# Moving the gated RMS finalisation of a Mamba-2 group into the forward scan of the next group

**Profiler page.** How to read it: one execution, slowest core, us unless ns; L and a number is a source line. 1 busy time by engine, 2 the same in 40 slices (tenths; PEclk the granted TensorE clock), 3 DMA queues, 4 the chain that set the end, 5 groups by cost and what they waited for, 6 DMA issues and landing times.

```text
span 12601.7 us, 165949 instructions; the slowest of 8 cores (12555.7 to 12601.7 us)
## 1 busy us (share of the span) xinstructions
PE 7239.9 (57%) x40673; PEld 4066.9 (32%) x40912; DVE 4823.1 (38%) x11863; ACT 5323.2 (42%) x13005; POOL 2486.7 (20%) x3544
## 2 busy tenths in 40 slices
PE   3445666665344566666645456666664545666666
PEld 2223344332222333433222233343322223334332
DVE  1334444513234444441223344445122344454513
ACT  3663444421466344442146634444214663444421
POOL 2111122212211112221221111222122111122212
PEclk8656666677666566667766566656776655665677
DMA  3000000024100000002310000000242000000022
GB/s 60 7 7 4 6 6 5 2 32 70 51 7 4 4 6 6 6 3 30 67 53 7 6 4 6 6 6 3 28 71 52 7 4 4 6 6 6 3 28 59
DMA packets 446032, 236.55 MB, mean 19 GB/s; under 512 B 408368, under 2 KB 416688, under 8 KB 445104
## 3 DMA queue, kind: packets, MB, share of 16 engines
q0 software_dynamic: 412992, 109.34, 9.0%
q1 hardware_dynamic: 32112, 116.58, 2.6%
HBM read 298.49 MB, written 36.70 MB: 27 GB/s over the span
## 4 chain that ended last, share of the span: by engine, by line
PE 39%; DVE 20%; ACT 17%; issue 12%; DMA 5%; POOL 5%; DVEq 1%; ACTq 1%; POOLq 0%; SPq 0%
DVE big L157 19%; PE PA L157 15%; ACT big L157 13%; PE PC L157 11%; PE PB L157 7%; POOL big L157 5%; PE PD L157 4%; ACT L157 4%; DMA wbuf<-w_in 2%; PE PT L157 2%; DMA big<-w_out 2%; DMA wbuf<-w_mod 1%; DVEq L153 1%; ACTq L153 1%; DVE ybT L157 0%
## 5 line engine op out<-in xcount | busy, mean ns | idle before, releaser
L157 POOL TENSOR_TENSOR big<-big 128x128 bf16<-128x128 f32 (+6 forms) x2846 | 1974.9, 694 | 5870.4 <-ACT big L157 2746.1
L157 PE MATMUL PA<-hT,wbuf 128*128 128x512 bf16 (+1 forms) x9812 | 2440.2, 412 | 954.2 <-DMA wbuf<-w_in 535.7
L157 PEld LDWEIGHTS PA<-hT,wbuf 128*128 128x128 bf16 x9984 | 1150.0, 118 | 2190.6 <-issue 1709.4
L157 PE MATMUL PC<-big 128*64 128x128 bf16 (+2 forms) x6885 | 1314.8, 306 | 733.5 <-DVE big L157 626.6
L157 DVE TENSOR_TENSOR big<-big 128x256 bf16<-128x256 bf16 (+4 forms) x2338 | 1108.8, 479 | 1240.3 <-ACT big L157 619.5
L157 ACT ACTIVATE big<-big 128x128 bf16<-128x128 f32 (+8 forms) x2988 | 1319.0, 458 | 508.9 <-DVE big L157 463.8
L157 ACT ACT_TABLE_LOAD x747 | 958.4, 1283 | 1185.2 <-PE PA L157 899.6
L157 DVE TENSOR_TENSOR big<-PA,big 128x128 bf16<-128x128 f32 x2304 | 665.5, 289 | 1574.7 <-ACT big L157 1569.5
L157 PE MATMUL PT<-identB,big 128*128 128x128 bf16 x2016 | 297.0, 299 | 1609.4 <-DVE big L157 1307.6
L157 PE MATMUL PA<-big 64*128 64x128 bf16 (+2 forms) x2240 | 639.9, 289 | 803.4 <-DVE big L157 478.2
L157 PE MATMUL PB<-cstB,big 128*128 128x128 bf16 x6144 | 1076.6, 302 | 0.0
(11 more groups left out here) (78 smaller groups left out, 8591.5 us busy)
## 6 DMA issues: line engine op xcount, KB each, us to landing
wbuf<-w_in POOLq DMA_DIRECT2D x240, 256.0 KB, 4.9
big<-xres SPq DMA_DIRECT2D x106, 512.0 KB, 3.4
xres<-big SPq DMA_DIRECT2D x54, 512.0 KB, 2.6
wbuf<-w_mod POOLq DMA_DIRECT2D x96, 256.0 KB, 7.1
big<-x SPq DMA_DIRECT2D x32, 512.0 KB, 3.5
big<-w_out POOLq DMA_DIRECT2D x64, 128.0 KB, 2.9
big<-w_proj_b POOLq DMA_DIRECT2D x32, 256.0 KB, 5.9
out<-big SPq DMA_DIRECT2D x16, 512.0 KB, 2.6
```

Source lines behind the costliest of these rows:

```text
L157: ins = getattr(e, name)(*a, **k)
```

**Old kernel.**

| | us |
|---|---|
| time, median of 2 runs (12498.24 to 12498.64) | 12498.44 |
| the profiled execution, its own time | 12603.27 |
| span of its slowest core | 12601.7 |
| PE busy in the span | 7239.9 (57%) |
| ACT busy | 5323.2 (42%) |
| DVE busy | 4823.1 (38%) |
| ACT table loads, 747 of them | 958.4 |

**Reference program.**

```python
def group_rms(u, groups):                 # RMS norm over each group of channels
    u = u.reshape(*sh[:-1], groups, sh[-1] // groups)
    return (u * lax.rsqrt(jnp.mean(u * u, -1, keepdims=True) + RMS_EPS)).reshape(sh)

def ssd_branch(z, xbc, dtr_f, dtr_b, conv_w, conv_b, dt_bias, a_log, d_skip, norm_w, ...):
    xbc = jax.nn.silu(dwconv_centred(xbc, conv_w, conv_b, n_rows))
    xs, bm, cm = jnp.split(xbc, ...)
    ...                                   # chunked scan forward (d=0) and backward (d=1), 4 groups x 4 heads
    y = (y_f + y_b + d_skip[:, None] * xh).reshape(bsz, L, B_WIDTH)
    return group_rms(y * jax.nn.silu(z), B_GROUPS) * norm_w, s_f, s_b

def reference(...):
    for l in range(DEPTH):                # 4 layers, 256 context + 2048 latent tokens, D_MODEL 1024
        out_l = hybrid_mixer(...)         # u = h @ w_in; branch A (HGRN2), branch B (ssd_branch), merge, w_out
        xl = layer_norm(DN_ALPHA * xl + gate_l * out_l, ln_g[l], ln_b[l])
```

**Patch.** The operations of a group's finalisation are no longer issued after its scans. They are recorded in a list and replayed in slices during the forward scan of the next group: ahead of `stage1` of each of the first jobs, ceil(n/36) operations of the list. A group has 2 weight loads and 9 times 13 operations, so a slice is 4 operations and the list lasts for 30 of the 72 jobs. The last group of a layer has no scan after it, and its list is replayed in one go. Inside the list the rounds follow one another (`g0`, `g1`, `g0`, ...) instead of being pipelined. The projection of z and the sum over channels move from PSUM banks PA and PC to bank PT, for both buffers of a round; the SiLU results share acc0 and the squares are in acc1, one buffer each where there were two. The scan's C-B product gets its own four slots in the lower halves of the PA banks.

```diff
@@ -53,6 +53,7 @@
         self.drr = {e: 0 for e in self.dsems}
         self.tag = ''
         self.annotate = False
+        self.rec = None
 
     def _deps(self, eng, reads, writes):
         need = {}
@@ -91,7 +92,17 @@
             self.last_write[w] = tok
             self.readers[w] = []
 
+    def replay(self, recs):
+        save = self.tag
+        for kind, eng, fn, reads, writes, tag in recs:
+            self.tag = tag
+            (self.op if kind == 'op' else self.dma)(eng, fn, reads, writes)
+        self.tag = save
+
     def op(self, eng, fn, reads=(), writes=()):
+        if self.rec is not None:
+            self.rec.append(('op', eng, fn, list(reads), list(writes), self.tag))
+            return
         writes = list(writes) + [r for r in reads if r[0] == 'P']
         reads = [r for r in reads if r[0] != 'P']
         waits = self._deps(eng, reads, writes)
@@ -101,6 +112,9 @@
         self._commit(tok, reads, writes)
 
     def dma(self, eng, fn, reads=(), writes=()):
+        if self.rec is not None:
+            self.rec.append(('dma', eng, fn, list(reads), list(writes), self.tag))
+            return
         waits = self._deps(eng, reads, writes)
         k = self.drr[eng]
         self.drr[eng] = (k + 1) % len(self.dsems[eng])
@@ -266,7 +280,7 @@
     PC = [nc.alloc_psum_tensor("PC%d" % i, [128, 512], F32) for i in range(2)]
     PD = nc.alloc_psum_tensor("PD", [128, 512], F32)
     PT = nc.alloc_psum_tensor("PT", [128, 1024], BF16)
-    rr = {'pa': 0, 'pb': 0, 'pc': 0, 'pd': 0, 'pai': 0}
+    rr = {'pa': 0, 'pb': 0, 'pc': 0, 'pd': 0, 'pai': 0, 'pcb': 0}
 
     def nxt(kind, n):
         v = rr[kind]
@@ -639,6 +653,7 @@
         S.op('act', C('mul', out=ncumT[:], in_=cumT[:], mul=-1.0), reads=['cumT'], writes=['ncumT'])
 
         S.barrier()
+        fin_rec = []
         P3 = max([p for p in phases if 30 <= p < 40] + [39 if 3 in phases else 0])
         for g in (range(4) if 3 in phases else ([0] if P3 >= 32 else [])):
             S.tag = 'p3.conv.g%d' % g
@@ -743,7 +758,8 @@
                         elif r == 2:
                             chain_c(qpos[i] + 1)
                     if r == 0:
-                        s1, pcb = slot('pa')
+                        sc_ = nxt('pcb', 4)
+                        s1, pcb = 'PA%d' % (sc_ % 2), PA[sc_ % 2][:, (sc_ // 2) * 128:(sc_ // 2) * 128 + 128]
                         cbs[i] = (s1, pcb)
                         S.op('pe', C('matmul', pcb, lhsT=bmT[:, tsl], rhs=cmT[:, tsl], start=True, stop=True), reads=['xbc'], writes=[s1])
                     s1, pcb = cbs[i]
@@ -783,40 +799,62 @@
                                  reads=[s2, 'xbc', 'pcol'], writes=[yk])
                         else:
                             S.op('dve', C('tensor_tensor', out=yacc[:, j, tsl], in0=yacc[:, j, tsl], in1=psy, op=ALU.add), reads=[s2, yk], writes=[yk])
-                pipeline(jobs, [lambda k, j: stage1(k, *j), lambda k, j: stage2(k, *j)], skew=2)
+                inj = fin_rec if d == 0 else []
+                nper = (len(inj) + 35) // 36
+
+                def stage1i(k, j):
+                    if inj and k < 36:
+                        S.replay(inj[k * nper:(k + 1) * nper])
+                    stage1(k, *j)
+                pipeline(jobs, [stage1i, lambda k, j: stage2(k, *j)], skew=2)
+                if d == 0:
+                    fin_rec = []
             S.tag = 'p3.fin.g%d' % g
-            wz = [load_w(w_in[l, :, C_Z + g * 256 + j * 128:C_Z + g * 256 + (j + 1) * 128]) for j in range(2)]
             TG2 = [(q * 256, (q + 1) * 256) for q in range(T // 256)] if P3 >= 35 else []
 
             def g0(k, tg):
                 t0, t1 = tg
                 n = t1 - t0
                 b = k % 2
-                sqt, sqk = SQ2[b]
-                pks = [inproj_fm(l, None, t0, t1, wz[j]) for j in range(2)]
+                sqt, sqk = acc2[1], ['acc1']
+                PTf = PT[:, :].bitcast(F32)
+                pks = []
+                for j in range(2):
+                    wkey_, wt_ = wz[j]
+                    ps_ = PTf[:, j * 256:j * 256 + n]
+                    S.op('pe', MM([(ps_, wt_[:, kk_, :], hT[:, kk_, t0:t1]) for kk_ in range(8)]), reads=[wkey_, 'hT'], writes=['PT'])
+                    pks.append(('PT', ps_))
                 for j in range(2):
                     pk, ps = pks[j]
-                    zb = acc2[j]
-                    S.op('act', C('activation', out=zb[:, 0:n], in_=ps, func=AF.Silu), reads=[pk], writes=['acc%d' % j])
+                    zb = acc2[0][:, j * 256:(j + 1) * 256]
+                    S.op('act', C('activation', out=zb[:, 0:n], in_=ps, func=AF.Silu), reads=[pk], writes=['acc0'])
                     S.op('dve', C('tensor_tensor', out=y2[j][b][:, 0:n], in0=yacc[:, j, t0:t1], in1=zb[:, 0:n], op=ALU.mult),
-                         reads=['acc%d' % j] + ['ya%d_%d' % (j, ti) for ti in range(t0 // 128, t1 // 128)], writes=['y2%d%d' % (j, b)])
+                         reads=['acc0'] + ['ya%d_%d' % (j, ti) for ti in range(t0 // 128, t1 // 128)], writes=['y2%d%d' % (j, b)])
                 for j in range(2):
                     S.op('act', C('activation', out=sqt[:, j * 256:j * 256 + n], in_=y2[j][b][:, 0:n], func=AF.Square), reads=['y2%d%d' % (j, b)], writes=sqk)
-                S.op('pe', C('matmul', PC[b][:, 0:n], lhsT=onesF, rhs=sqt[:, 0:n], start=True, stop=False)
-                     + C('matmul', PC[b][:, 0:n], lhsT=onesF, rhs=sqt[:, 256:256 + n], start=False, stop=True), reads=sqk + ['cst'], writes=['PC%d' % b])
+                S.op('pe', C('matmul', PTf[:, 0:n], lhsT=onesF, rhs=sqt[:, 0:n], start=True, stop=False)
+                     + C('matmul', PTf[:, 0:n], lhsT=onesF, rhs=sqt[:, 256:256 + n], start=False, stop=True), reads=sqk + ['cst'], writes=['PT'])
 
             def g1(k, tg):
                 t0, t1 = tg
                 n = t1 - t0
                 b = k % 2
-                sqt, sqk = SQ2[b]
-                S.op('act', C('activation', out=sqt[:, 0:n], in_=PC[b][:, 0:n], func=AF.Ln, scale=1.0 / 256, bias=epsR[:, 0:1]), reads=['PC%d' % b, 'epsR'], writes=sqk)
+                sqt, sqk = acc2[1], ['acc1']
+                S.op('act', C('activation', out=sqt[:, 0:n], in_=PT[:, :].bitcast(F32)[:, 0:n], func=AF.Ln, scale=1.0 / 256, bias=epsR[:, 0:1]), reads=['PT', 'epsR'], writes=sqk)
                 S.op('act', C('activation', out=sqt[:, 0:n], in_=sqt[:, 0:n], func=AF.Exp, scale=-0.5), reads=sqk, writes=sqk)
                 for j in range(2):
                     S.op('dve', C('scalar_tensor_tensor', out=ybT[:, g * 2 + j, t0:t1], in0=y2[j][b][:, 0:n], scalar=pc(PC_BNW + l * 8 + g * 2 + j),
                                   in1=sqt[:, 0:n], op0=ALU.mult, op1=ALU.mult), reads=['y2%d%d' % (j, b), 'pcol'] + sqk, writes=['ybT'])
             S.tag = 'p3.fin.g%d' % g
-            pipeline(TG2, [g0, g1])
+            S.rec = []
+            wz = [load_w(w_in[l, :, C_Z + g * 256 + j * 128:C_Z + g * 256 + (j + 1) * 128]) for j in range(2)]
+            for k_, tg_ in enumerate(TG2):
+                g0(k_, tg_)
+                g1(k_, tg_)
+            fin_rec, S.rec = S.rec, None
+            if g == 3 or 3 not in phases:
+                S.replay(fin_rec)
+                fin_rec = []
         if l == 0:
             dump("ybT", ybT[:], ['ybT'])
```

**Outcome.** Change in run time: +3.3%.

| | before | after |
|---|---|---|
| time, median of the timed executions, us | 12552.58 (12498.24 to 12628.96) | 12978.2 (12893.25 to 13047.08) |
| profiled execution, its own time, us | 12603.27 | 12893.25 |
| span of its slowest core, us | 12601.7 | 12891.6 |
| ACT table loads | 747 | 875 |

The ratio of after to before is 1.0329, 95% interval 1.0291 to 1.0367: slower, and outside the predicted range. The 12498 us that the forecast starts from are the two fastest of ten executions of the kernel before, and the profiled one, 12603 us, lies within their range.

A forecast was written before the change was run, and what follows sets the result against it. The prediction took in-order ACT to bound the finalisation's rounds, in place and deferred. From 12498 us, -708 (leaving its place) + 710 (back in the scan) + 108 (last groups) gave about 12610 us, range 12420 to 12790.

The forecast's parts named there:

- What leaves its place: Finalisation between a scan and the next convolution: 59 of some 66 us go, 12 times, -708 us.
- ACT's work in a deferred round: Forward scan: per round, exponentials 2.2 us, six activations about 2.5 us, table loads 3.7 us on average.
- ACT's waits in a deferred round: Forward scan: ACT waits in order for projection and sum, some 3 us; a round takes about 11.5 us.
- an even balance: Deferred groups: 59 us saved and 59 us added each, -708 against +710 us; deferral only breaks even.
- strongest rival: Forward scan: slices stall the two-job skew, round 13.5 us, 18 us more per deferred group, 12825 us; slower 0.16.
- The last group: Each layer's last finalisation loses pipelining: rounds 10 us against 7, 27 us more, 4 layers +108 us.
- Four loads in some rounds: Forward scan: slice borders between the two SiLUs double the to-and-back loads of 1.28 us in four rounds of nine.

**Why the prediction was wrong.**

**The main cause, in numbers.** The change made the kernel slower by 413 us (ratio 1.0329) for two reasons. First, table loads of ACT. In place, a group's finalisation cost 59.6 us, and 46.4 us when its SiLU was replaced by Exp so that no table had to be loaded: 16 loads were worth 13.2 us. Deferred into the scan it costs 78.7 us, and 43.0 us with that replacement: 26 loads are worth 35.7 us. So over the 12 deferred groups (three in each of four layers) the loads add 270 us, and all that the deferral saves beside them is 41 us (3.4 us a group), a net of 229 us. Second, the last group of each layer is still finalised on its own but without pipelining and with one buffer of each kind: 109.7 us instead of 67.3, 170 us over 4 layers. With the old code put back for that group alone the ratio fell from 1.0329 to 1.0148, and its finalisation to 67.2 us. The times without loads come from one execution each.

**Why nothing was hidden, although ACT was busy less than half of the scan.** The scan is a loop through in-order engines: PE's product, ACT's exponential, DVE's or POOL's multiplication, and PE again two jobs, 3 us, later. SiLUs among the exponentials cost a load there and a load back, 2.6 us with the SiLUs' own 0.8 on top, and every engine behind ACT soon stands still; afterwards ACT waits for them. Where PE stands while it waits does not matter much: with the sum over channels moved two jobs later, PE's 56.2 us of waiting for it fell to 0.6, its waits at two other matmuls of the scan rose from 16 to 68 us, and the scan fell by 13 us only, from 189.6 to 176.2. The loads were worth 36 us in either place of the sum. In five kernels with a deferred finalisation the scan grew by more than the work added to ACT: by 78.7 us for 56, by 65.3 for 55 with the late sum, by 73.8 for 45 with fewer loads, by 43.0 for 20 without loads, and by 29.5 for 20 without loads and with the late sum.

**What leaves its place: right.** The forecast took 59 us away for each of 12 groups, 66 us of finalisation less the wait for weights that only moves on to the next convolution. The traces give 59.6. After the change ACT stands idle for 7.30 us at the start of the next convolution, the first projection of which waits for its weights; it was 7.13 us at the finalisation before.

**ACT's work in a deferred round: right.** The forecast counted 26 loads a group, because the slices of four operations cut between the two SiLUs in four rounds of nine, and 8.4 us of ACT's time in a round with the scan's exponentials. The page counts 128 loads more, which is 12 times 10 and 4 times 2, and ACT's busy time in a scan rose by 55 us, 6.2 us a round on top of the scan's 2.2.

**The step that failed: ACT's waits in a deferred round.** The forecast put 3 us of waiting on ACT's own 8.4, to 11.5 us a round, 59 us a group. It counted only waits for the finalisation's own projection and sum, and treated the scan's work as something that fills ACT's gaps. From the start of a deferred scan to the ninth sum over channels (third layer, 123 us) ACT was busy for 75.1 us, so a round took 13.7 us, 8.3 of work and 5.3 of waiting:

```profile
7925.00:8048.00 123.00, 61.16 (x383) 43.86 (x384) 39.49 (x111) 75.08 (x143) 13.29 (x28) 0.71 0.00 1
```

(us, then busy us of PE, PE's weight loads, DVE, ACT, POOL, the granted clock, DMA share, GB/s.) The waits of ACT in a whole scan before the change (72 jobs; total us, times, longest), and in these 123 us, which hold some 28 jobs (the last line gives count, busy us, mean ns, and the idle time before):

```profile
ACT big L157 <- DVE big L157: 22.9, 18, 2.5
ACT big L157 <- PE PB L157: 16.5, 14, 1.7
ACT big L157 <- PE PD L157: 9.6, 7, 2.1
```

```profile
ACT big L171 <- PE PT L171: 9.5, 6, 2.3
ACT big L171 <- PE PB L171: 5.8, 4, 1.8
ACT big L171 <- PE PD L171: 3.5, 2, 3.0
L171 ACT CAST big<-big 128x256 bf16<-128x256 f32 x8 | 3.2, 404 | 10.5 <-DVE big L171 10.5
```

The scan's own waits, for its products in the PSUM banks PB and PD and for DVE ahead of the copy of its state, are 19.8 us. At the rate of the scan before they would be some 19 us (49.0 / 72 x 28): the added work filled none of them. The waits for the projection and the sum in the bank PT, which the forecast priced at 3 us a round, are 9.5 us, and 12.3 us with two table loads that stood ahead of a SiLU, 1.4 us a round. The rest are waits for DVE inside the finalisation, waits of other table loads, and gaps too short to be listed. So the engines of the scan had been stopped by ACT, and ACT waited for them in turn. These 2.2 us a round (13.7 instead of 11.5) turned an even balance into +229 us. The forecast had this case as its strongest rival, a round of 13.5 us and 12825 us in all, and gave slower by over 2% a chance of 0.16; the size of the round was right, and the last group's further 62 us, with a kernel before that took 12552.6 us over all executions instead of the 12498.4 us it was reckoned from, carried the time past it.

**The last group: mechanism right, size too small.** The forecast had 27 us for each layer, measured 42.4. Its round of 10 us took 11.6. It took the sum over channels at the 1.10 us that it has in the pipelined finalisation; between waits for ACT it takes 2.05 us, at a granted clock of 0.56 for the stage, where the old code put back has 0.73. The second SiLU waits 0.62 us for DVE's product of the first, because both write one shared buffer. The 0.95 us and the 0.62 us make the 1.6 us.

**Four loads in some rounds: not the main cause.** With the slices cut so that no round had four loads, 8 of 26 loads went but only 4.9 us of the scan, and the ratio was 1.0267.

Left open: the 43 us that a deferred finalisation adds even without table loads are split only in part, 13 us by the place of the sum. PE's own added work, 22 to 34 us of busy time in a scan, was taken away in no run. Whether a scan with a longer distance between its two products could hide the rest was not tried. What is left with neither cost, 29.5 us without loads and with the late sum, is 17 us less than the 46.4 us in the old place without loads: there moving a group would have paid.

**What to carry to other kernels.**

Before work is moved into a loop to fill an engine's idle time, ask what ended that idle time: here ACT was idle for 55% of the scan, but its exponentials stood on the loop, so the work put ahead of them lengthened it. Operations that need another activation table are a poor filler, since they bring a load there and a load back among the loop's own exponentials; in place, 16 loads a group had cost 13 us, and in the scan 26 cost 36. And what is left without a host, here the last of four groups, should keep its pipelined code: that was 170 of 413 us.

**What the runs showed of the hardware.**

The price of a table load is not its duration. Each takes 1.283 us on average in every page, but one load was worth 0.83 us in the old place (13.2 / 16, with the granted clock of the stage up from 0.77 to 0.85), 1.37 us in the scan (35.7 / 26), and 0.6 us for the second pair of a round (4.9 / 8).

The Trainium skill, "ScalarE: Activation LUTs", section "What ACT_TABLE_LOAD costs", gives the same 1283 ns and adds a drain of about 1380 ns to each switch. The traces do not show that drain: the load of 7985.85 follows the end of an exponential at 7985.84, and the SiLU starts at 7987.15, 0.02 us after the load. In the traces before and after, the next activation starts within 0.013 us of the end of every load.

The waits of TensorE alone do not tell its granted clock. In the last group's finalisation it works 50.5 of 110 us with waits of 4.00 and 2.00 us in each round, and the granted clock is 0.56, close to the lower of its levels (1.2 of 2.4 GHz); the same work pipelined ran at 0.73, and a sum over channels that takes 2.05 us there took 1.10 us in the pipelined finalisation. But a scan with a deferred finalisation had 0.68 with waits of up to 8.2 us, and the scan before had 0.55, busy for 76 of 109 us and with no wait over 1.3 us. No run here separates what decides it.
